# Taking out the purposeless products ahead of sub-layer 2's second turn and second routing

### Which function is being tuned?

```python
def hier_moe(h, w_rg_l, w_re_l, w_e1_l, w_e3_l, w_e2_l):
    ...
    lg = (x @ w_rg_l).astype(f32)
    g_sel = jnp.argmax(lg, -1)
    ...
    le = (x @ w_re_l).astype(f32).reshape(-1, N_GROUPS, EXP_PER_GROUP)
    le_sel = jnp.take_along_axis(le, g_sel[:, None, None], 1)[:, 0]
    top_v, top_i = lax.top_k(le_sel, TOP_K_INNER)
    w_top = jax.nn.softmax(top_v, -1) * p_sel
    ...
    hid = jax.nn.silu(jnp.einsum('nd,edf->nef', x, w_e1_l)) * jnp.einsum('nd,edf->nef', x, w_e3_l)
    y = jnp.einsum('nef,efd->nd', hid * gate.astype(x.dtype)[..., None], w_e2_l)
    return y.reshape(B_, T_, D_)

def trunk_layer(x, mod, latent, ...):
    ...
    x = layer_norm(DEEPNORM_ALPHA * x + gate1 * y, ln_g_l[0], ln_b_l[0])
    y = hier_moe(x * (1 + scale2) + shift2, w_rg_l, w_re_l, w_e1_l, w_e3_l, w_e2_l)
    x = layer_norm(DEEPNORM_ALPHA * x + gate2 * y, ln_g_l[1], ln_b_l[1])
    return x, states
```

### What was edited?

The calls of `hold_clock` ahead of the second turn (one product in layer 0, three in layer 1) and the one between the second turn and the second routing (four products of 256 columns in each layer) are removed. The calls before the ranking stay. No other instruction is changed.

```diff
                 tokens_back(0)
                 if l + 1 < DEPTH:
 
-                    hold_clock(1)
                     pe.wait_ge(router_mod_loaded[0], 16)
                     w = early_slot[1].rearrange("p (k n) -> p k n", k=KT)
                     router_mod(ROUTER_MODS[0], [w[:, k, :] for k in range(KT)], True, False)
-                else:
-                    hold_clock(3)
                 turn_x(l, 1, 1, 6)
-                hold_clock(4, psum[:, 4, W // 2:W])
                 x_turned(l, 1, 1)
                 route(1)
                 tokens_back(1)
```

### Where does the old version spend its time?

One profiled execution on the slowest core, in us unless ns is written; L12 is line 12 of the kernel. 1 busy time (PEld: TensorE's weight loads), 2 busy tenths in 40 slices (PEclk: granted clock), 3 DMA queues, 4 the chain that ended last, 5 costly groups with the idle time before them and its releaser, 6 DMA issues.

```text
span 1311.2 us, 19022 instructions
## 1 busy us (share of the span) xinstructions
PE 1270.4 (97%) x7504; PEld 776.7 (59%) x7504; DVE 630.0 (48%) x1227; ACT 267.0 (20%) x572; POOL 138.8 (11%) x115
## 2 busy tenths in 40 slices
PE   6999999999999999999999999999999999999995
PEld 2675577467744655555548656855884465555552
DVE  1225455476333655445452345555753356454444
ACT  0021221233301221111120212213440112111111
POOL 0003432022200000000000034301230000000000
PEclk9999999999999999999999999999999999999998
DMA  9954653756649999999993536254445589999991
GB/s 375 342 215 174 245 210 136 265 232 266 233 161 374 364 429 427 428 429 427 430 418 135 216 136 219 99 200 157 152 155 226 208 331 429 427 429 427 430 426 65
DMA packets 47096, 375.30 MB, mean 286 GB/s; under 512 B 15272, under 2 KB 19512, under 8 KB 23864
## 3 DMA queue, kind: packets, MB, share of 16 engines
q1 hardware_dynamic: 38544, 371.14, 70.2%
q10 hardware_dynamic: 8488, 3.29, 1.0%
HBM read 370.07 MB, written 4.33 MB: 286 GB/s over the span
## 4 chain that ended last, share of the span: by engine, by line
PE 86%; DVE 6%; DMA 5%; issue 1%; ACT 1%; DVEq 0%; SPq 0%; ACTq 0%
PE psum L1272 17%; PE psum L1411 13%; PE psum L1219 9%; PE psum L1266 9%; PE psum L1471 7%; PE psum L1297 6%; PE psum L1311 4%; DMA ring<-in_stream 4%; PE psum L964 3%; PE psum L1419 3%; PE psum L1381 2%; PE psum L1027 2%; PE psum L947 2%; DMA tbuf<-in_stream 1%; DVE tbuf L2372 1%
## 5 line engine op out<-in xcount | busy, mean ns | idle before, releaser
L1272 PE MATMUL psum<-ring,hT 128*128 128x512 f32 x512 | 228.7, 594 | 1.2 <-DVE hT L1896 0.8
L1272 PEld LDWEIGHTS psum<-ring,hT 128*128 128x128 f32 x512 | 93.5, 190 | 103.4 <-issue 101.1
L1266 PE MATMUL psum<-hT,ring 128*128 128x256 f32 x608 | 136.7, 380 | 0.0
L1266 PEld LDWEIGHTS psum<-hT,ring 128*128 128x128 f32 x608 | 113.7, 190 | 17.8 <-issue 3.5
L1411 PE MATMUL psum<-ch,tbuf 128*64 128x256 f32 x1024 | 113.3, 379 | 0.0
L1411 PE MATMUL psum<-ring,tbuf 128*64 128x256 f32 x960 | 106.8, 379 | 1.2 <-DMA ring<-in_stream 1.2
L1411 PEld LDWEIGHTS psum<-ch,tbuf 128*64 128x64 f32 x1024 | 73.4, 137 | 42.9 <-issue 8.0
L1411 PEld LDWEIGHTS psum<-ring,tbuf 128*64 128x64 f32 x960 | 68.7, 137 | 43.3 <-issue 7.7
L1297 PE MATMUL psum<-ring,tbuf 128*128 128x512 f32 x192 | 82.7, 592 | 0.0
L2546 POOL TENSOR_SCALAR ldata<-ldata 128x512 f32<-128x512 f32 x24 | 50.6, 2107 | 221.1 <-ACT ldata L1716 221.1
L2352 DVE TENSOR_SCALAR tbuf<-psum,tbuf 128x512 f32<-128x512 f32 x32 | 24.0, 751 | 103.9 <-PE psum L1471 103.8
(11 more groups left out here) (349 smaller groups left out, 1616.6 us busy)
## 6 DMA issues: line engine op xcount, KB each, us to landing
ring<-in_stream SPq DMA_DIRECT2D x104, 2048.0 KB, 11.2
ch<-in_stream SPq DMA_DIRECT2D x51, 2048.0 KB, 17.7
bias_ring<-in_b_in SPq DMA_DIRECT2D x26, 256.0 KB, 8.0
ring<-in_stream SPq DMA_DIRECT2D x6, 1024.0 KB, 16.1
ldata<-in_ldata SPq DMA_DIRECT2D x2, 2329.0 KB, 17.2
tbuf<-in_stream SPq DMA_DIRECT2D x2, 2048.0 KB, 14.2
hbuf<-in_ln SPq DMA_DIRECT2D x4, 1024.0 KB, 9.5
ldata<-in_stream SPq DMA_DIRECT2D x2, 2048.0 KB, 12.3
```

What stands on the lines that cost most here:

```text
L1266: mm = pe.matmul(psum[:, b, part * G * P:(part + 1) * G * P], w[:, k, (2 * g + part) * P:(2 * g + part + 1) * P], hT[:, k, :], start=(k == ...
L1272: mm = pe.matmul(bank(PJ + g), hT[:, k, g * P:(g + 1) * P], w[:, k, :], start=(k == 0), stop=(k == KT - 1))
```

### What were the times without the change?

| | before |
|---|---|
| median of 3 runs (lowest to highest) | 1317.57 us (1317.52 to 1317.87) |
| the profiled execution's own time | 1312.94 us |
| its span in the profile | 1311.2 us |
| mean granted clock of TensorE | 0.996 |
| TensorE busy (matmul) | 1270.4 us (97%) |
| VectorE / ScalarE / GpSimd busy | 630.0 / 267.0 / 138.8 us |
| mean HBM traffic | 286 GB/s |

### Faster or slower?

Slower: a run takes 0.55% more time than it did.

| | before | after |
|---|---|---|
| median (lowest to highest), 5 runs each | 1317.52 us (1313.52 to 1317.87) | 1321.89 us (1321.57 to 1321.94) |
| ratio of the runs, 95% interval | | 1.0055 (1.004 to 1.0071) |
| the profiled execution's own time | 1312.94 us | 1321.89 us |
| its span | 1311.2 us | 1320.0 us |
| mean granted clock of TensorE | 0.996 | 0.990 |

The kernel is slower, by about half a per cent. Its runs before differ among themselves by 4.4 us (three lie near 1317.6 us, two near 1313.5), and the profiled one was quicker still, so the two spans differ by more (8.8 us) than the medians (4.4 us). The ratio is an estimate over all the runs; it is not the quotient of the two medians, which is 1.0033 and takes the upper group of the runs before.

What follows compares the result with a forecast made beforehand. The prediction took TensorE, busy nearly the whole span, to bound the kernel. No clock fall gave 1317.5 us, one about 1320.5, two about 1324; it forecast 1321.0 us, range 1317.2 to 1325.5, with chance 0.58 of slower by over 0.2%.

Steps and rivals of the forecast that it cites:

- the removal by itself brings nothing: Around the second turn: a gap of about 0.1 us a layer leaves the path, at most 0.2 us in all.
- The rival by which the products were merely in the way, or a halt itself costs something: Experiments' restart theory: each TensorE halt at a wait has its own price, the clock is a side show; no chance given.
- more likely than not: Around the second turn and routing: with TensorE idle 4.6 us of 5.6 in layer 1, its granted clock falls to about 0.50.
- layer 1 was the surer one: The clock fall was held surer in layer 1 than in layer 0, where real products stand between the gaps.
- 2 to 5 us for a layer: Estimated price for each layer whose clock falls: slower routing, later expert selection, stretched transposes and remaining purposeless products.
- the doubled routing: Second routing, layer 1: its 1.93 us doubles at half clock, and VectorE's selection of experts starts that much later.
- rank products queue after them: Ahead of the ranking: remaining purposeless products stretch at half clock and rank products wait behind them; no separate size.
- about 1324: Forecast time in us if the clock falls in both layers.
- the base under it: The time with no clock fall, 1317.5 us, to which the price of falls was added.
- one fall (1320.5): Forecast case: the clock falls in one layer only, time about 1320.5 us.

### Why was the prediction right, and what in it was mis-sized?

The main cause of the slower time: without the purposeless products TensorE stands still for 0.8 to 2.7 us ahead of the second turn and 1.75 us behind it, its granted clock falls from 1.00 to 0.50 in both layers, and what the experts wait for runs at half speed. In layer 1 the clock stayed at 0.50 from about 1062 to beyond 1075 us, and the stretch from the first routing to the first gather took 21.8 us instead of 16.9; in layer 0, 18.4 instead of 16.8. Together that is 6.5 us in this pair of traces, and 6.9 us in a second execution of the changed kernel. The size follows the time at the lower clock: in layer 0 the clock stood at 0.50 for 3.4 us in one execution and 6.8 us in the other, and the losses were 1.6 and 3.2 us; in layer 1 TensorE worked for about 11.0 and 8.5 us at 0.50, and the losses were 4.9 and 3.7 us.

That the removal by itself brings nothing was right. The removed products lay in waits for VectorE and ScalarE: with only those ahead of the second turn taken out, layer 0, where the clock stayed up, took 16.81 us against 16.79. The rival by which the products were merely in the way, or a halt itself costs something, falls with the same number. It falls with another too: with only the four narrow products behind the turn taken out, TensorE stood still for 1.75 us and the second routing still began 8.30 us after the first in both layers, as before.

That the clock falls, "more likely than not", was right, and in both layers: all three traced executions with both groups of products out in both layers show it at 0.50 in both layers. The Trainium skill ("TensorE: Matmul & The Clock Gate", section "What's actually happening") says that the slow state is the default and activity lifts it, and lists two states, half and full speed. The traces agree on the levels: around the change, whole microseconds read 1.00 or 0.50, and values in between stand where a change lies inside the microsecond.

That layer 1 was the surer one because real products stand between the gaps in layer 0 was not borne out. Layer 0 fell as well, and not even both gaps are needed: with only the four narrow products behind the turn taken out, the one halt of 1.75 us, transposes ahead of it and the 20-column routing behind it, brought the clock down in both layers and cost 3.2 and 3.0 us. Conversely the products ahead of the turn matter less than the longer halt suggests: without them alone, the clock fell in layer 1's 2.7 us halt, but the narrow products behind the transposes had it back up when the routing began (1.86 us). That cost 1.4 us there, and 1.6 us more in a second fall during layer 1's gather.

The price, "2 to 5 us for a layer", was about right as a whole: 1.6 and 4.9 us in one execution, 3.2 and 3.7 in another; 1.6 lies below the range. In it, the doubled routing was one part only. Taken apart for the first execution, layer 1 lost 0.9 us between the transposes and the routing, 1.6 us between the routing and the ranking's input, and 2.5 us because the purposeless products left in front of the ranking ran at half clock and held it up (0.1 us came back later). In layer 0 the routing's part was 0.2 us and the wait in front of the ranking 1.4 us: there the transposes back and real products stand in the queue too. So the step "rank products queue after them" was the largest term over both layers: 3.9 of 6.5 us there, and 3.7 of 6.9 in the second execution, where in layer 1 alone it was 1.3 of 3.7. It could not be bought back by shortening the queue: with two of those four products the ranking began right behind its input, but the clock fell again during the gather, which took 5.25 us instead of 3.81, and the time stayed the same (1319.5 against 1319.8 us). What brought on that second fall is open.

The step that was mis-sized is the sum for two falls, "about 1324": the time was 1321.9. Its price, 6.5 us over 1317.5, was right; the base under it was not. That the forecast of 1321.0 us lay within 0.9 us is in part luck: it stood between the cases of one fall (1320.5) and of two (1324), and two falls came on a lower base. 1317.5 us was at the upper edge of what the unchanged kernel does; in the two later comparisons its median was 1315.3 and 1313.1 us, and in the first of them alone it ran from 1311.9 to 1317.6. Part of that spread shows in the traces: the same first transposes took 1.9 us in some executions and up to 3.65 us in others, as TensorE came to full speed earlier or later after the start. The same page and section of the Trainium skill says that the watch on activity runs freely and does not start with the kernel, so that the point of the change varies. The traces fit this without showing its cause: the same code in layer 0 met the fall 0.8 and 1.6 us into the routing in two executions, and the same code in layer 1 lost 3.6, 3.7 and 4.9 us in three. The longest runs of the unchanged kernel (1317.2 to 1317.6 us), at the level of the base, show a mean granted clock of 0.991 against 0.995 to 0.997 in all its other runs of that comparison. So the base of 1317.5 probably held lost clock of its own; in which stretch stays open, since no such run was traced.

### What carries over to other kernels?

Here products without a purpose that fill a wait of TensorE cost nothing where they end with the wait; what they are worth is read from the granted clock and from how long the work right behind the wait takes. Remove or shorten them one place at a time and trace each: here the four that fill only 1.75 us, between two stretches of light work, cost 6.2 us in the traces when they alone were taken out, nearly as much as all of them. Judge such a change by the stretch around it in the trace and over several executions, since the loss of one layer moved by over a microsecond between executions of the same code. A first estimate of the price, from these traces (1.6 us for 3.4 us at 0.50, 3.2 for 6.8, 4.9 for 11.0): a little under half of the time that TensorE works at the lower clock.

### What did the runs show of the hardware that had not been expected?

The clock can fall while TensorE is already working again. With the four narrow products out, it fell in layer 0 just after 436 us, more than a microsecond after the 1.75 us halt had ended at 434.80.

It can also fall where little has been changed: in two kernels (only the products ahead of the turn out; the whole change with fewer products ahead of the ranking) layer 1's gather, whose own code is untouched and which ran at 1.00 before, met a second fall some microseconds after the first had ended, and took 5.44 and 5.25 us instead of 3.81.

At the start of the kernel the clock column is not to be trusted. In the kernel after it reads 1.00 for all of the first windows, where the work was at half speed by its own durations:

```profile
15.00:18.00 3.00, 3.00 (x16) 1.00 1.01 421
```

The 16 passes of L964 that begin at 14.97 took 3.64 us in all; in the kernel with only layer 1 changed the same 16 took 1.92 us. Three of the other traces do show 0.50 in this stretch. One is the whole change with fewer products ahead of the ranking: it reads 0.50 from 17 to 26, and the first turn's transposes took 3.65 us there. But at 9.37 us, where 16 passes of the same kind took 3.38 us, that trace reads 1.00 too. It looks as if the column's records begin only with a later fall of the clock, which is not shown; at the start the durations have to be read instead.
